# Weight splits one unit ahead, and light experts' gate and up products with heads and rests in one stationary operand

## The chip, the cores and the metric

One Trainium2 chip, one NeuronCore of it. The time is the device time of one execution in microseconds (us); three runs of the kernel before gave 1384.66 to 1387.67, median 1385.17.

## What is computed

Two layers of a hybrid encoder on 256 positions of width 1024, all in float32. Each layer has a token mixer (sliding-window attention beside a linear recurrence, one input and one output projection), a residual with layer norm, a channel mixer, and a second residual with layer norm. The channel mixer is a dense SwiGLU in layer 0 and an eight-expert SwiGLU with two experts per position in layer 1:

```python
def swiglu(x, w_gate, w_up, w_down):
    return (jax.nn.silu(x @ w_gate) * (x @ w_up)) @ w_down

def moe_swiglu(x, router_w, w_gate, w_up, w_down):
    logits = (xf @ router_w).astype(jnp.float32)
    top_vals, top_idx = lax.top_k(logits, TOP_K)
    top_w = jax.nn.softmax(top_vals, axis=-1)
    comb = jnp.sum(jax.nn.one_hot(top_idx, N_EXPERTS) * top_w[..., None], axis=1)
    for e in range(N_EXPERTS):
        ye = swiglu(xf, w_gate[e], w_up[e], w_down[e])
        out = out + comb[:, e:e + 1] * ye
```

Widths: dense hidden 2816, expert hidden 3584, model 1024.

## The kernel before

**Heads and rests.** TensorE (PE) multiplies in a reduced 32-bit form, so every operand is split in two: a head (rounded by ScalarE, ACT) and a rest (what VectorE, DVE, finds by subtracting the head). A product is three matmuls, head by head, head by rest and rest by head (`three`, L1446 to L1450).

**Weights.** All weights stream once, in 391 units of 1 MB (128 x 2048). SyncE (SP) issues one DMA per unit into one of 8 slots of `stage`, as soon as PE has finished with the unit eight before it (`unit_used`). ACT copies the unit's head into one of four slots of `head` (L540, `split` on ACT), which waits until PE has finished with the unit four before. DVE then writes the rest into the stage slot itself (L886, `split` on DVE). PE waits for that rest (`unit_ready`).

**Chunks.** A chunk is 256 hidden columns and takes three units: two halves of gate and up (8 blocks of 128 inputs), and one of down. The dense mixer has 11 chunks on two tiles of 128 positions. Each expert has 14 chunks (112 in all) on one tile of up to 128 gathered positions. For chunk c, PE turns the hidden block of c (`turn_hidden`, L1666), does gate and up of chunk c + 1 into a PSUM bank, and then down of chunk c. ACT applies silu to the gate half (L584), DVE multiplies with the up half (`hidden`, L928), PE turns it, ACT takes the head of the turned block (L589 or L745) and DVE its rest (L933 or L1293).

**Light experts.** Experts are handled in sets (0), (1, 2), (3, 4), (5, 6), (7). Places 1, 3, 5 and 7 hold the experts with few positions (at most 64, `LIGHT`); they are chosen at run time by small DVE steps (`ranks`, `first_units`, `ordered`, `overflow`) in the first chunks of place 0. Before the change only the down product of a light chunk is narrowed: the turned block's head and rest stand side by side as one 128-column stationary operand, so that down takes 8 matmuls and not 12 (`down_light`, L1697 and L1699); gate and up take 24 as in a heavy chunk. The positions of a set are gathered during the chunks 5 to 12 of the set before: four matmuls on PE (L1771), a gain and a head on ACT (L753, L763), a rest on DVE (L1310).

**Order.** Each engine's queue is written out by hand in the loops `experts` and `dense_chunks`, and engines wait for each other by semaphores. Per routed chunk c, ACT's queue before is: gather work, split of unit 3c + 3, head of the turned block, splits of 3c + 4 and 3c + 5, silu of chunk c + 1. DVE's is the same with rests, and `hidden` of c + 1 last.

## Time and profile before

| | |
|---|---|
| median of three runs | 1385.17 us |
| the profiled execution, its own time | 1385.23 us |
| its span, first to last instruction | 1383.5 us |
| PE, DVE, ACT busy | 96%, 82%, 68% of the span |
| mean granted TensorE clock | 0.986 of 2.4 GHz |
| moved by DMA | 421.8 MB, 305 GB/s over the span |
| first silu of the routed experts to the last | 412 to 1363 us |

Engine names are as above, with POOL for GpSimd. A matmul of 512 columns is recorded with about 0.39 us, but the next one starts 0.23 us later, since they are pipelined: PE's time is read from the starts. DMA's share is the mean busy share of 16 DMA engines. An idle time in square brackets stands in front of an instruction, with what ended it.

### The profile page before, as it was taken

How to read it: one execution, taken by the hardware profiler on the slowest of the kernel's cores; microseconds unless marked ns; L12 is line 12 of the kernel's file. 1: busy time of each engine (PE TensorE's matmuls, PEld its weight loads, DVE VectorE, ACT ScalarE, POOL GpSimd, SP SyncE). 2: the span in 40 equal slices, each digit the busy share in tenths (PEclk: the TensorE clock that was granted, in tenths of full speed). 3: DMA queues.
4: the chain of work that ended last, by engine and by line, in shares of the span. 5: the costliest groups of instructions: out<-in, count | busy, mean ns of one | idle time of the engine just before them, and what ended most of it. 6: DMA issues, size and time to landing. Idle time of an engine off the chain costs nothing.

```text
span 1383.5 us, 16731 instructions
## 1 busy us (share of the span) xinstructions
PE 1332.7 (96%) x6410; PEld 1081.0 (78%) x6410; DVE 1134.5 (82%) x1027; ACT 945.1 (68%) x962; POOL 68.5 (5%) x49
## 2 busy tenths in 40 slices
PE   9999999999989999999999999999999999999995
PEld 7877888879867778777788877788887778888774
DVE  6785755469779999888888998888889888888987
ACT  5656333356756778777777777777777887777774
POOL 2000500015001010000000000000000000000000
PEclk9999999999999999999999999999999999999998
DMA  9633655535327999999999999999999999999992
GB/s 353 253 137 133 223 183 184 191 142 183 126 104 289 346 349 369 367 374 359 364 375 377 367 373 367 357 374 374 375 363 384 371 375 370 377 374 367 388 378 80
DMA packets 59767, 421.82 MB, mean 305 GB/s; under 512 B 6896, under 2 KB 7056, under 8 KB 9504
## 3 DMA queue, kind: packets, MB, share of 16 engines
q1 hardware_dynamic: 57440, 413.16, 79.1%
q0 software_dynamic: 1856, 7.37, 1.5%
q8 instruction: 53, 0.87, 0.2%
q14 instruction: 34, 0.28, 0.1%
q10 hardware_dynamic: 384, 0.13, 0.0%
HBM read 418.02 MB, written 2.62 MB: 304 GB/s over the span
## 4 chain that ended last, share of the span: by engine, by line
PE 76%; DVE 13%; ACT 7%; DMA 2%; issue 2%; POOL 0%; SPq 0%; ACTq 0%; DVEq 0%
PE ps L1448 22%; PE ps L1450 22%; PE ps L1449 22%; DVE rest L886 9%; ACT head L540 5%; PE ps L1666 2%; PE ps L1699 1%; PE ps L1697 1%; PE ps L1771 1%; ACT xg_sum L753 1%; DMA rel_bias_by_distance<-rb_rows 1%; DMA bias<-rel_bias_by_distance 1%; PE ps L1541 1%; DVE st L1134 1%; PE ps L1514 1%
## 5 line engine op out<-in xcount | busy, mean ns | idle before, releaser
L886 DVE TENSOR_TENSOR rest<-stage,head 128x2048 fp32r<-128x2048 f32 x391 | 903.8, 2339 | 133.6 <-ACT head L540 133.5
L540 ACT ACTIVATE head<-stage 128x2048 fp32r<-128x2048 f32 x391 | 733.8, 1911 | 12.2 <-DMA stage<-units 9.9
L1448 PE MATMUL ps<-head,xg_head 128*128 128x512 f32 x896 | 363.0, 405 | 10.8 <-DVE rest L886 10.2
L1450 PE MATMUL ps<-head,xg_rest 128*128 128x512 f32 x896 | 350.2, 391 | 0.0
L1449 PE MATMUL ps<-rest,xg_head 128*128 128x512 f32 x896 | 349.9, 391 | 0.0
L1448 PEld LDWEIGHTS ps<-head,xg_head 128*128 128x128 f32 x896 | 168.4, 188 | 55.2 <-DVE rest L886 24.3
L1450 PEld LDWEIGHTS ps<-head,xg_rest 128*128 128x128 f32 x896 | 168.2, 188 | 36.4
L584 ACT ACTIVATE act_sb<-ps 128x256 f32<-128x256 f32 (+1 forms) x123 | 49.8, 405 | 209.7 <-PE ps L1450 209.7
L1449 PEld LDWEIGHTS ps<-rest,xg_head 128*128 128x128 f32 x896 | 168.9, 188 | 30.8
L1448 PE MATMUL ps<-head,hT_head 128*128 128x512 f32 x312 | 122.5, 393 | 3.3 <-DVE rest L886 3.3
L1450 PE MATMUL ps<-head,hT_rest 128*128 128x512 f32 x312 | 122.1, 391 | 0.0
L1449 PE MATMUL ps<-rest,hT_head 128*128 128x512 f32 x312 | 122.0, 391 | 0.0
L589 ACT ACTIVATE hT_head<-ps 128x256 fp32r<-128x256 f32 (+1 forms) x67 | 28.2, 421 | 113.9 <-PE ps L1666 113.0
L1448 PE MATMUL ps<-head,xT_head 128*128 128x512 f32 x240 | 95.8, 399 | 3.0 <-DVE hid L928 1.4
L1449 PE MATMUL ps<-rest,xT_head 128*128 128x512 f32 x240 | 94.2, 393 | 0.0
L1450 PE MATMUL ps<-head,xT_rest 128*128 128x512 f32 x240 | 94.2, 392 | 0.0
L1697 PE MATMUL ps<-head,hT_head 128*128 128x512 f32 x224 | 90.8, 405 | 0.7 <-DVE hT_head L1293 0.7
L1699 PE MATMUL ps<-rest,hT_head 128*64 128x512 f32 x224 | 88.3, 394 | 0.0
L1448 PEld LDWEIGHTS ps<-head,hT_head 128*128 128x128 f32 x312 | 58.7, 188 | 16.3 <-issue 4.5
L928 DVE TENSOR_TENSOR hid<-act_sb,ps 128x256 f32<-128x256 f32 (+1 forms) x123 | 54.2, 441 | 18.4 <-ACT act_sb L584 18.4
L1450 PEld LDWEIGHTS ps<-head,hT_rest 128*128 128x128 f32 x312 | 58.9, 189 | 12.4
L1449 PEld LDWEIGHTS ps<-rest,hT_head 128*128 128x128 f32 x312 | 58.9, 189 | 11.8
(246 smaller groups left out, 1320.4 us busy)
## 6 DMA issues: line engine op xcount, KB each, us to landing
stage<-units SPq DMA_DIRECT2D x391, 1024.0 KB, 6.4
ln_rows<-ln_g POOLq DMA_DIRECT2D x4, 512.0 KB, 5.5
ln_rows<-ln_b POOLq DMA_DIRECT2D x4, 512.0 KB, 7.4
rel_bias_by_distance<-rb_rows POOLq DMA_DIRECT2D x1, 1536.0 KB, 12.3
xT_in<-x_channels SPq DMA_DIRECT2D x2, 512.0 KB, 6.8
xa<-x SPq DMA_DIRECT2D x1, 1024.0 KB, 23.4
bias<-rel_bias_by_distance POOLq DMA_DIRECT2D x1, 1024.0 KB, 12.1
out<-xa SPq DMA_DIRECT2D x4, 256.0 KB, 2.0
```

What stands on the lines that cost most here:

```text
L540: act.activation(head[:, k % HEAD_SLOTS, :], stage[:, k % STAGE_SLOTS, :], ACT.Copy).then_inc(head_ready, 1)
L584: act.activation(act_sb[:, 0:banks, :], ps[:, 0:banks, 0:FC], ACT.Silu).then_inc(act_ready, 1)
L589: act.activation(turned_head(g)[:, :, 0:banks * P], ps[:, bank, :].rearrange("p (k s) -> p k s", k=2)[:, :, 0:banks * P], ACT.Copy).then_i ...
L753: act.activation(xg_sum[:, k, 0:n], gathered(again, s, k), ACT.Identity, scale=vec(1, "ln1_g", k), bias=vec(1, "ln1_b", k)).then_inc(xg_ga ...
L886: dve.tensor_tensor(rest[:, k % STAGE_SLOTS, :], stage[:, k % STAGE_SLOTS, :], head[:, k % HEAD_SLOTS, :].bitcast(F32), ALU.subtract).then ...
L928: dve.tensor_tensor(hid[:, 0:banks, :], act_sb[:, 0:banks, :], ps[:, 0:banks, FC:2 * FC], ALU.mult).then_inc(hid_ready, 1)
L1448: pe.matmul(dst, lhs_head, rhs_head, start=start, stop=False, skip_group_check=True)
L1449: pe.matmul(dst, lhs_head, rhs_rest, start=False, stop=False, skip_group_check=True)
L1450: return pe.matmul(dst, lhs_rest, rhs_head, start=False, stop=stop, skip_group_check=True)
L1666: last = pe.transpose(ps[:, bank, f * SEQ + i * P:f * SEQ + (i + 1) * P], hid[:, i, f * P:(f + 1) * P], ident[:, :])
L1697: pe.matmul(ps[:, 4 + h, :], turned_light(g)[:, f, :], wh, start=(start and f == 0), stop=False, skip_group_check=True)
L1699: last = pe.matmul(ps[0:HALF_CAP, 4 + h, :], turned_light(g)[:, f, 0:HALF_CAP], wr, start=False, stop=(stop and f == 1), skip_group_check= ...
```

## The change

Four things are done. **One unit ahead:** in the routed experts, ACT and DVE split each weight unit one place earlier, so that silu of chunk c + 1 stands behind the splits of 3c + 5 and 3c + 6, and an extra split stands ahead of the first one. **Light gate and up:** the rests of a light expert's gathered positions go into the upper 64 columns of `xg_head`, and gate and up become 16 matmuls (128 columns with the weight's head, 64 with its rest). The upper 64 output rows then hold the corrections. ACT copies them down to `lower_half`, PE adds them to the lower rows by a product with an identity (`fold`, between the two halves of the down product of the chunk before), and only then ACT does silu, on 64 rows. `hidden` and the turning work on 64 rows too. **Ranking:** the small DVE steps move behind `hidden` of the next chunk and are spread out. **Dense start:** gate and up of the first chunk, its silu and its `hidden` go tile by tile. The semaphore count of `hidden` gets one more step for that (`gated_count`).

```diff
+            def silu_by_tile(used):
+                for i in range(TT):
+                    if i < TT - 1:
+                        act.wait_ge(tile_gated, i + 1)
+                    else:
+                        act.wait_ge(unit_used, used)
+                    act.activation(act_sb[:, i, :], ps[:, i, 0:FC], ACT.Silu).then_inc(act_ready, 1)
+
+            def silu_light(used, c):
+                act.wait_ge(unit_used, used)
+                if c == LIGHT_CHUNKS[0]:
+                    act.wait_ge(count_taken, 1)
+                act.activation(lower_half[:, :], ps[HALF_CAP:P, 0, :], ACT.Copy).then_inc(lower_taken, 1)
+                act.wait_ge(folded, light_count(c))
+                act.activation(act_sb[0:HALF_CAP, 0, :], ps[0:HALF_CAP, 0, 0:FC], ACT.Silu).then_inc(act_ready, 1)
...
                 split(k0 + 2)
+                split(k0 + 3)
                 silu(k0 + 2, 1)
                 for c in range(MOE_CHUNKS):
...
                     if c < MOE_CHUNKS - 1:
-                        split(k0 + 3 * c + 3)
+                        split(k0 + 3 * c + 4)
...
                     if c < MOE_CHUNKS - 1:
-                        split(k0 + 3 * c + 4)
                         split(k0 + 3 * c + 5)
-                        silu(chunk_gated(k0, c + 1), 1)
+                    if c < MOE_CHUNKS - 2:
+                        split(k0 + 3 * c + 6)
+                    if c < MOE_CHUNKS - 1:
+                        if light(again, c + 1):
+                            silu_light(chunk_gated(k0, c + 1), c + 1)
+                        else:
+                            silu(chunk_gated(k0, c + 1), 1)
...
+            RANKING = ((half_numbers,), (compare,), (ranks, lambda: ordered(pos_by, pos)), (), (first_units,),
+                       (lambda: ordered(comb_by, comb[:, :, 1:]),), (), (overflow,))
...
+                    if p in LIGHT and not again:
+                        last = dve.tensor_tensor(xg_head[:, s % 2, k, upper_cols], xg_sum[:, k, lower_cols],
+                                                 xg_head[:, s % 2, k, lower_cols].bitcast(F32), ALU.subtract)
...
-                    if not again and c == 0:
-                        ranks()
-                    if not again and c == 1:
-                        first_units()
-                        ordered(pos_by, pos)
-                    if not again and c == 5:
-                        ordered(comb_by, comb[:, :, 1:])
-                    if not again and c == 7:
-                        overflow()
...
+                    if not again and c < len(RANKING):
+                        for part in RANKING[c]:
+                            part()
...
+            def gate_up_by_tile(k, half, ready=None):
+                unit_ready(k)
+                for i, tok in enumerate(TILES):
+                    if ready:
+                        ready(i)
+                    for kk in range(4):
...
+            def gate_up_light(k, half, c):
+                s, a = SET_OF[c // EXPERT_CHUNKS]
+                unit_ready(k)
+                for kk in range(4):
+                    n = 4 * half + kk
+                    wh, wr = (r[:, kk * 512:(kk + 1) * 512] for r in unit(k))
+                    pe.matmul(ps[:, 0, :], xg_head[:, s % 2, n, a * CAP:(a + 1) * CAP], wh, start=(n == 0), stop=False,
+                              skip_group_check=True)
+                    last = pe.matmul(ps[0:HALF_CAP, 0, :], xg_head[:, s % 2, n, a * CAP:a * CAP + HALF_CAP], wr,
+                                     start=False, stop=False, skip_group_check=True)
+                last.then_inc(unit_used, 1)
+
+            def fold(c):
+                pe.wait_ge(lower_taken, light_count(c))
+                pe.matmul(ps[0:HALF_CAP, 0, :], ident_r[:, :], lower_half[:, :], start=False, stop=True,
+                          skip_group_check=True).then_inc(folded, 1)
...
+                    for h in range(2):
+                        if light(again, c):
+                            down_light(n, g0 + c, inside == 0, inside == EXPERT_CHUNKS - 1, h)
+                        else:
+                            down(n, g0 + c, inside == 0, inside == EXPERT_CHUNKS - 1, [(0, slice(0, P))], (h,))
+                        if h == 0 and next_light:
+                            fold(c + 1)
```

Where the instructions stand. The line numbers of the changed kernel differ from those before (L540 is L554 there, L886 is L925, L928 is L967 or L980).

ACT, in a light chunk that also gathers for the next set; before, from the silu of one chunk to the silu of the next:

```order
L584 ACTIVATE act_sb<-ps 128x256
L753 ACTIVATE xg_sum<-ps,par 128x256
L763 ACTIVATE xg_head<-xg_sum 128x256
L540 ACTIVATE head<-stage 128x2048
L745 ACTIVATE hT_head<-ps 128x2x64
L540 ACTIVATE head<-stage 128x2048 x2
L584 ACTIVATE act_sb<-ps 128x256
```

and ACT now, from the copy of the upper rows to the next one:

```order
L614 ACTIVATE lower_half<-ps 64x512
L616 ACTIVATE act_sb<-ps 64x256
L785 ACTIVATE xg_sum<-ps,par 128x256
L795 ACTIVATE xg_head<-xg_sum 128x256
L554 ACTIVATE head<-stage 128x2048
L777 ACTIVATE hT_head<-ps 128x2x64
L554 ACTIVATE head<-stage 128x2048 x2
L614 ACTIVATE lower_half<-ps 64x512
```

The rows look alike, but the split behind silu is now that of the unit for down (3c + 4), where it was that of the second gate and up half (3c + 3); the copy `lower_half` and its wait for PE are new.

PE, from the end of gate and up into down of a light chunk that gathers; before:

```order
L1448 MATMUL ps<-head,xg_head 128x512
L1449 MATMUL ps<-rest,xg_head 128x512
L1450 MATMUL ps<-head,xg_rest 128x512
L1771 MATMUL ps<-sel,xt_head 128x256 x2
L1771 MATMUL ps<-sel,xt_rest 128x256 x2
L1697 MATMUL ps<-head,hT_head 128x512
L1699 MATMUL ps<-rest,hT_head 64x512
```

and now:

```order
L1753 MATMUL ps<-head,xg_head 128x512
L1755 MATMUL ps<-rest,xg_head 64x512
L1888 MATMUL ps<-sel,xt_head 128x256 x2
L1888 MATMUL ps<-sel,xt_rest 128x256 x2
L1808 MATMUL ps<-head,hT_head 128x512
L1810 MATMUL ps<-rest,hT_head 64x512
...
L1762 MATMUL ps<-lower_half,ident_r 64x512
L1808 MATMUL ps<-head,hT_head 128x512
L1810 MATMUL ps<-rest,hT_head 64x512
```

Each block of gate and up has two matmuls where it had three, and the folding product (L1762) stands between the first four matmuls of down and the last four.

DVE at the first two routed chunks; before (L1241 to L1249 are `ranks`):

```order
L886 TENSOR_TENSOR rest<-stage,head 128x2048
L928 TENSOR_TENSOR hid<-act_sb,ps 128x256
L886 TENSOR_TENSOR rest<-stage,head 128x2048
L1241 TENSOR_SCALAR upper<-slots 128x128
L1242 TENSOR_TENSOR half_slots<-slots,upper 128x128
L1243 SCALAR_TENSOR_TENSOR key<-count,slots 128x7
L1245 TENSOR_TENSOR more_than<-key 128x49
L1248 TENSOR_REDUCE rank<-more_than 128x7
L1249 TENSOR_TENSOR is_rank<-rank,slots 128x49
L933 TENSOR_TENSOR hT_rest<-ps,hT_head 128x2x128
L886 TENSOR_TENSOR rest<-stage,head 128x2048 x2
L928 TENSOR_TENSOR hid<-act_sb,ps 128x256
```

and now:

```order
L925 TENSOR_TENSOR rest<-stage,head 128x2048 x2
L967 TENSOR_TENSOR hid<-act_sb,ps 128x256
L925 TENSOR_TENSOR rest<-stage,head 128x2048
L985 TENSOR_TENSOR hT_rest<-ps,hT_head 128x2x128
L925 TENSOR_TENSOR rest<-stage,head 128x2048 x2
L967 TENSOR_TENSOR hid<-act_sb,ps 128x256
L1293 TENSOR_SCALAR upper<-slots 128x128
L1294 TENSOR_TENSOR half_slots<-slots,upper 128x128
```

A second split stands ahead of the first `hidden`, and the ranking steps have left the place between a split and the rest of the turned block.

## Rows read from the trace of the kernel before

**Rows 1.** The page: PE's busy line, and the chain by engine.

```profile
PE 1332.7 (96%) x6410; PEld 1081.0 (78%) x6410; DVE 1134.5 (82%) x1027; ACT 945.1 (68%) x962; POOL 68.5 (5%) x49
...
PE 76%; DVE 13%; ACT 7%; DMA 2%; issue 2%; POOL 0%; SPq 0%; ACTq 0%; DVEq 0%
```

**Rows 2.** Stretches, experts 0, 1, 2, 5, 7: us, engines' busy, clock, DMA, GB/s.

```profile
412.00:542.60 130.60, 124.02 (x560) 100.21 (x561) 116.36 (x105) 94.78 (x88) 12.74 (x6) 0.99 0.89 337
542.60:662.60 120.00, 116.09 (x533) 90.08 (x532) 106.12 (x87) 93.55 (x90) 0.00 (x0) 1.00 0.97 365
662.60:781.70 119.10, 118.94 (x537) 97.50 (x536) 105.79 (x73) 87.75 (x72) 0.00 (x0) 1.00 0.98 374
...
1020.70:1137.90 117.20, 115.92 (x533) 89.79 (x532) 104.44 (x85) 91.77 (x91) 0.00 (x0) 1.00 0.98 373
...
1257.00:1363.00 106.00, 105.70 (x469) 81.48 (x468) 95.48 (x69) 80.07 (x68) 0.00 (x0) 1.00 0.88 343
```

**Rows 3.** Timeline of ACT, two silus in a heavy expert: start, us, instruction, [idle before].

```profile
944.97 0.39 ACT L584 ACTIVATE act_sb<-ps 128x256 f32<-128x256 f32 x1 [1.47 <-PE ps L1450]
...
953.39 0.39 ACT L584 ACTIVATE act_sb<-ps 128x256 f32<-128x256 f32 x1 [1.47 <-PE ps L1450]
```

**Rows 4.** Timeline of ACT, one gathering chunk of light expert 3.

```profile
849.12 0.39 ACT L584 ACTIVATE act_sb<-ps 128x256 f32<-128x256 f32 x1 [1.66 <-PE ps L1450]
849.60 0.57 ACT L753 ACTIVATE xg_sum<-ps,par 128x256 f32<-128x256 f32 x1
850.19 0.42 ACT L763 ACTIVATE xg_head<-xg_sum 128x256 fp32r<-128x256 f32 x1
850.52 1.90 ACT L540 ACTIVATE head<-stage 128x2048 fp32r<-128x2048 f32 x1
852.32 0.26 ACT L745 ACTIVATE hT_head<-ps 128x128 fp32r<-128x128 f32 x1
852.48 3.72 ACT L540 ACTIVATE head<-stage 128x2048 fp32r<-128x2048 f32 x2
857.85 0.39 ACT L584 ACTIVATE act_sb<-ps 128x256 f32<-128x256 f32 x1 [1.66 <-PE ps L1450]
```

**Rows 5.** Timeline of DVE, the same chunk.

```profile
850.53 0.42 DVE L928 TENSOR_TENSOR hid<-act_sb,ps 128x256 f32<-128x256 f32 x1
...
852.45 2.29 DVE L886 TENSOR_TENSOR rest<-stage,head 128x2048 fp32r<-128x2048 f32 x1 [1.17 <-ACT head L540]
854.66 0.28 DVE L1293 TENSOR_TENSOR hT_head<-ps,hT_head 128x128 fp32r<-128x128 f32 x1
```

**Rows 6.** Timeline of PE, the same chunk: first and last matmul of a half.

```profile
854.80 0.50 PE L1448 MATMUL ps<-head,xg_head 128*128 128x512 f32 x1 [0.44 <-DVE rest L886]
...
857.43 0.39 PE L1450 MATMUL ps<-head,xg_rest 128*128 128x512 f32 x1
```

**Rows 7.** Line L739: durations in ns, min/median/max (ACT, 512 columns from PSUM).

```profile
L739 ACT ACTIVATE ye_head<-ps,slot_w x16: 677/684/696, 544.7 to 1368.6; 128x512 fp32r<-128x512 f32 x16
```

**Rows 8.** Timeline of ACT, two silus of expert 7, which gathers nothing.

```profile
1290.65 0.39 ACT L584 ACTIVATE act_sb<-ps 128x256 f32<-128x256 f32 x1 [1.58 <-PE ps L1450]
...
1298.27 0.39 ACT L584 ACTIVATE act_sb<-ps 128x256 f32<-128x256 f32 x1 [1.65 <-PE ps L1450]
```

**Rows 9.** Timeline of PE at the dense mixer's second chunk.

```profile
122.74 0.50 PE L1448 MATMUL ps<-head,xT_head 128*128 128x512 f32 x1 [1.41 <-DVE hid L928]
```

**Rows 10.** Timeline of DVE: `hidden` of routed chunks 0 and 4.

```profile
412.41 0.42 DVE L928 TENSOR_TENSOR hid<-act_sb,ps 128x256 f32<-128x256 f32 x1 [0.16 <-ACT act_sb L584]
...
453.38 0.41 DVE L928 TENSOR_TENSOR hid<-act_sb,ps 128x256 f32<-128x256 f32 x1
```

**Rows 11.** Stretches of 3.4 us in expert 0, columns as in rows 2.

```profile
429.60:433.00 3.40, 1.55 (x7) 1.24 (x7) 3.40 (x2) 2.32 (x3) 0.00 (x0) 1.00 0.97 390
433.00:436.40 3.40, 3.40 (x11) 2.62 (x10) 3.13 (x3) 0.19 (x1) 0.00 (x0) 0.50 0.18 72
```

**Rows 12.** Line L540: ACT's idle time ahead of its 391 splits, us and times.

```profile
  DMA stage<-units: 9.9, 5
```

More of the change, by code:

```diff
@@ L370, in light, with light_count @@
             return not again and c // EXPERT_CHUNKS in LIGHT
+        LIGHT_CHUNKS = [c for c in range(MOE_CHUNKS) if c // EXPERT_CHUNKS in LIGHT]
+        def light_count(c):
+            return LIGHT_CHUNKS.index(c) + 1
         def weights_at(s):
@@ L1712, in dense, with tile_free @@
                 k0 = MIX_UNITS
-                for half in range(2):
-                    gate_up(k0 + half, half, xT_head, xT_rest, TILES, x_ready)
+                def tile_free(i):
+                    pe.wait_ge(hid_ready, i + 1)
+                gate_up(k0, 0, xT_head, xT_rest, TILES, x_ready)
+                gate_up_by_tile(k0 + 1, 1)
                 for c in range(DENSE_CHUNKS):
                     last = c == DENSE_CHUNKS - 1
-                    if not last:
-                        pe.wait_ge(hid_ready, c + 1)
+                    if c == 0:
+                        gate_up_by_tile(k0 + 2, 0, tile_free)
+                    elif not last:
+                        pe.wait_ge(hid_ready, gated_count(c))
                         gate_up(k0 + 3 * c + 2, 0, xT_head, xT_rest, TILES)
@@ L1855, in experts @@
                             pe.wait_ge(xg_ready, piece_of(again, s + 1, KD - 1) + 1)
-                        gate_up(k0 + 3 * c + 2, 0, *x_of(c + 1))
-                    if not last:
-                        gate_up(k0 + 3 * c + 3, 1, *x_of(c + 1))
+                        for half in range(2):
+                            if light(again, c + 1):
+                                gate_up_light(k0 + 3 * c + 2 + half, half, c + 1)
+                            else:
+                                gate_up(k0 + 3 * c + 2 + half, half, *x_of(c + 1))
+                    next_light = not last and light(again, c + 1)
                     if inside == 0 and e:
```

109 lines of the change are left out of this document (76 added, 33 removed).

## The prediction

> **What bounds the kernel now.** I read the page first. PE is busy 96% of the span and carries 76% of the chain; DVE and ACT together carry 20% of it [rows 1]. So somewhere PE waits for the two splitting engines, and the question is where. The stretches by expert answer it [rows 2]. Expert 2 is heavy: 119.1 us with PE busy 118.9. Expert 1 is light, has less PE work in down, and still takes 120.0 us, with PE busy 116.1 and its weight loads down from 97.5 to 90.1 us. Expert 3 is like expert 1, expert 5 takes 117.2. A light expert is therefore not bound by PE. The clock is at 1.00 in all of these, so it plays no part in them.
>
> In a heavy expert, two silus are 8.42 us apart [rows 3]. Thirty-six matmuls at 0.23 us, the spacing in rows 6, are 8.3 us and the two turnings 0.2: PE is full there, and nothing in this change takes a matmul from a heavy chunk.
>
> In a light, gathering chunk two silus are 8.73 us apart [rows 4], although 32 matmuls, the gather and the turning need about 8.0. Here is the loop. ACT does silu at 849.12, gain, head, and only then the split at 850.52 of the unit that holds the second gate and up half. DVE, idle for 1.17 us, takes its rest at 852.45, until 854.74 [rows 5]. PE, having waited, starts that half at 854.80 and its last matmul at 857.43 [rows 6]. Silu follows 0.42 later, at 857.85. So silu waits for a half that waits for a split that is queued behind silu: 1.40 + 1.93 + 2.35 + 2.63 + 0.42 = 8.73. Without a gather the same loop has no gain and head, and takes 7.62 us [rows 8].
>
> **One unit ahead and the light gate and up, taken together.** The split of the second half now stands ahead of silu, so that loop is cut. What is late next is ACT's own queue. From the start of silu to where its second pair of splits ends (with 0.10 overlap) it is busy 852.48 + 3.72 - 0.10 - 849.12 = 6.98 us [rows 4], and the gathered work is in that. In front of silu stands the new copy of 64 x 512 from PSUM. No such copy is in the trace; the nearest is 512 columns on 128 rows, 0.68 us [rows 7]. It may take as little as the 256-column silu (0.39) or as much as 0.68; I take 0.68, since the columns are the same. Then ACT waits for PE: 0.06 us is what PE needs from DVE's end at 854.74 to its start at 854.80; I take 0.12 because a stationary operand has to be loaded too. Then 0.42 from the folding matmul to silu, as from 857.43 to 857.85. The new period is 0.68 + 0.12 + 0.42 + 6.98 = 8.20 us, 0.53 less than 8.73. Behind the waiting ACT stand the split for down and the gather's gain; PE needs neither for another 4 us, and the wait is already in the 8.20. The fold stands on PE behind four matmuls of down (0.9 us), which run while ACT copies.
>
> Twenty-four light chunks gather (eight each in experts 1, 3 and 5): 24 x 0.53 = 12.7 us. Without a gather ACT's queue would be 7.08 (8.20 less 1.12), but DVE has three splits, hidden and a rest, 3 x 2.20 + 0.33 + 0.20 = 7.13 with the overlaps, and hidden stands behind two of the splits while ACT waits for the turned block. I take 7.5, near the present 7.62; the ends are 7.1 and 7.62. 32 chunks x 0.12 = 3.8 us (0 to 17). The light experts give **-16.5 us**. PE's saving itself (24 matmuls become 16, one fold comes on top: 7 x 0.23 = 1.6 us a chunk) counts for nothing beyond this, because PE is not what ends the chunk.
>
> The Trainium skill ("Perfetto Trace Analysis", section Identifying Performance Opportunities) says to improve the most-contended engine, and PE has the highest occupancy here. By it, 56 light chunks x 1.6 = 90 us would go, and the time would be near 1295. Rows 2 speak against that: expert 1 already has less PE work than expert 2 and takes longer.
>
> **Cover in heavy chunks.** hidden now stands behind splits that wait for the first half of gate and up to be done. Counted from PE's turning, that half is done after 0.2 + 12 x 0.23 = 3.0 us; ACT's last split then ends at 3.2 + 1.9 = 5.1, DVE's at 7.4, hidden at 7.8, and PE asks for it at 8.4, when down of the chunk before is done. So down covers it with 0.6 us to spare, and I cost it at nothing. If that cover were gone, each 0.1 us would cost 5.6 us over 56 heavy chunks.
>
> **Start of expert 0.** From hidden of chunk 0 to that of chunk 4 are 453.38 - 412.41 = 40.97 us [rows 10], for four chunks that PE could do in 4 x 8.42 + 0.8 (a turning of sel, slot weights) = 34.5. The ranking stands between splits there. Now a second split of 2.29 stands ahead of the first hidden (412.4 becomes 414.7), and the ranking comes behind hidden in small parts: 414.7 + 34.5 = 449.2, that is 4.2 earlier. The other ten chunks hold some more stall: 130.6 in all, against 14 x 8.42 + 8 gathers x 0.46 + 0.8 = 122.4, so 8.2 in sum at most, 4.0 left after this. POOL's work (12.7 us in this stretch) [rows 2] still falls on DVE, so I take a third, 1.3. **-5.5 us**, between -2 and -8.2.
>
> **Dense start.** PE stands 1.41 us for hidden of the first chunk [rows 9]. Tile by tile, the first tile's silu and hidden run while PE does the second tile (2.7 us), and the second's while PE does the first tile of the next unit: **-1.4 us**. The dense chunks after that are PE's, so it stays.
>
> **What is paid.** The last chunk has copy, wake-up and fold, 1.2 us, partly behind down of the chunk before: **+0.4**. DMA: 42 units of 1.049 MB are 44.0 MB; expert 2 moved 374 GB/s at a share of 0.98, so about 382 when full, or 115.3 us an expert. Light experts at 120.0 - 8 x 0.53 - 6 x 0.12 = 115.0 are right there. ACT hardly ever waits for a DMA before the change (9.9 us in five waits) [rows 12], but one unit ahead means each unit is wanted a third of a chunk, 2.8 us, sooner. I take **+2 us**, between 0 and 8.
>
> The clock: a gathering light chunk leaves PE 8.20 - (25 x 0.23 + 0.46 + 0.2) = 1.8 us of rest, most of it in one piece ahead of the turning. In expert 0, a stretch with PE busy 1.55 of 3.40 us was followed by one at a clock of 0.50, 1.2 GHz [rows 11]. Such a stretch costs at most half of its 3.4 us, 1.7, and some 0.4 is slack; 1.3 each. I take three falls, **+4 us**, between 0 and 24 x 1.3 = 31.
>
> **Sum.** -16.5 - 5.5 - 1.4 + 0.4 + 2 + 4 = -17.0 us, against the profiled execution's 1385.23 (span 1383.5; its time is within 0.1 of the median of the three runs). **1368.2 us.**
>
> **Rivals.** *All cover holds, no fall of the clock, no wait for DMA, all stalls of expert 0 gone:* -16.5 - 8.2 - 1.4 + 0.4 = -25.7, 1359.5. For it: the clock stood at 1.00 through all light experts. *DMA becomes the bound:* expert 1 moved 365 at 0.97, 376 when full, 117.1 us an expert; then experts 1 and 3 give 2.9 each, expert 5 gives 0.1 and expert 7 nothing: 1385.2 - 5.9 - 5.5 - 1.4 + 0.4 = 1372.8. For it: a share of 0.97 to 0.98 already. Against: units land well before ACT takes them. *The fold gives back what the split ahead gained:* if copy, wake-ups and fold take 0.53 more than 1.22, silu is as far apart as before, the light experts give nothing, and the time is 1378.7 without falls of the clock, some 1383 with three. *Slower, by the clock:* PE's rest in the light chunks lowers the clock again and again. At 1.3 us each, 16 falls (21/1.3) eat the whole gain; one in every second light chunk is 28 x 1.3 = 36, 1385.2 - 21 + 36 = 1400. For it: the rest of 1.8 us is as long as the 1.85 us that PE did not work in rows 11. Against: the first half of gate and up follows in every chunk.
>
> **How the numbers follow.** A measurement of this kernel can tell about 0.2%, 2.8 us, from no change. Forecast (1362 to 1376) 0.50; all cover 0.15; DMA 0.12; fold gives back 0.13, of which 0.07 lies within 0.2%; slower by the clock 0.08; the skill's rule 0.01; something faster that I don't see 0.01. Faster 0.50 + 0.15 + 0.12 + 0.06 + 0.02 = 0.85, same 0.07, slower 0.08. The range goes from 1357 (all cover, and a little from chunks without a gather) to 1381 (fold gives back).
>
> **What would show it.** Right: silus 8.2 apart in gathering light chunks and about 7.5 elsewhere; ACT with a wait of some 0.5 ahead of silu that PE's fold ends; hidden of routed chunk 4 about 36.7 us after the time 412.4; no stop of PE at the dense second chunk; heavy experts still at 119 us. Wrong: ACT's splits waiting for DMA in light experts, a granted clock below 1.00 there, heavy chunks above 8.42, or light chunks as far apart as before with another instruction in front of silu.

## The result, and the profile after

| | before | after |
|---|---|---|
| median, runs beside each other | 1384.73 us (7 runs) | 1379.29 us (7 runs, 1375.95 to 1381.58) |
| ratio | | 0.9953, 95% interval 0.994 to 0.9967 |
| the profiled execution, its own time | 1385.23 us | 1376.52 us |
| its span | 1383.5 us | 1374.7 us |
| mean granted TensorE clock in it | 0.986 | 0.977 |

The change is 5.4 us faster, inside the range, of the sign that was forecast, but a third of the 17.0 us that were forecast. The profiled execution is 2.8 us under the median; the other six have mean clocks of 0.972 to 0.979.

The page of the changed kernel, PE's busy line and the chain by engine (before: [rows 1]):

```profile
PE 1285.2 (93%) x6018; PEld 983.5 (72%) x6018; DVE 1138.0 (83%) x1052; ACT 983.7 (72%) x1020; POOL 66.7 (5%) x49
...
PE 67%; DVE 22%; ACT 7%; issue 2%; DMA 2%; POOL 0%; ACTq 0%; DVEq 0%; POOLq 0%
```

Experts 0, 1, 2, 3, 5 and 7 after, from the first silu of each; columns as in [rows 2]:

```profile
411.53:541.93 130.40, 124.09 (x558) 100.62 (x558) 119.60 (x114) 96.88 (x88) 11.02 (x6) 0.97 0.90 336
541.93:658.80 116.87, 102.55 (x436) 65.72 (x437) 105.61 (x95) 100.51 (x104) 0.00 (x0) 0.99 0.98 379
658.80:778.38 119.58, 118.95 (x536) 96.62 (x534) 107.23 (x73) 89.76 (x73) 0.00 (x0) 1.00 0.97 371
778.38:896.68 118.30, 104.57 (x436) 66.73 (x437) 106.03 (x95) 100.78 (x104) 0.00 (x0) 0.97 0.96 372
...
1016.03:1134.62 118.59, 106.14 (x436) 67.30 (x437) 104.34 (x85) 99.43 (x104) 0.00 (x0) 0.96 0.96 372
...
1253.81:1355.73 101.92, 92.45 (x376) 56.59 (x376) 94.27 (x68) 86.80 (x80) 0.00 (x0) 1.00 0.90 356
```

PE has some 100 matmuls fewer in a light expert. Expert 1 is 3.2 us shorter and expert 7 4.1 us, but expert 5 is 1.4 us longer, and the clock, 1.00 in all light experts before, is 0.96 to 0.99 in three of them. Expert 0 kept its 130.4 us, at 0.97. Stretch by stretch the span's 8.8 us come from: start to the end of the dense mixer -2.1, mixer and router of layer 1 +1.6 (a stretch that takes 124.6 to 128.3 us in the profiles of the runs below, whose code is the same there), expert 0 -0.2, light experts -7.5 (463.2 to 455.7), heavy ones +0.8, behind the last silu -1.5 (rounded, so they add up to -8.9).

ACT in two gathering chunks of light expert 1 after (timeline: start, us, instruction, [idle before]; before: [rows 4]):

```profile
608.16 0.60 ACT L614 ACTIVATE lower_half<-ps 64x512 fp32r<-64x512 f32 x1
609.29 0.38 ACT L616 ACTIVATE act_sb<-ps 64x256 f32<-64x256 f32 x1 [0.54 <-PE ps L1762]
609.57 0.55 ACT L785 ACTIVATE xg_sum<-ps,par 128x256 f32<-128x256 f32 x1
610.15 0.42 ACT L795 ACTIVATE xg_head<-xg_sum 128x256 fp32r<-128x256 f32 x1
610.48 1.89 ACT L554 ACTIVATE head<-stage 128x2048 fp32r<-128x2048 f32 x1
612.28 0.26 ACT L777 ACTIVATE hT_head<-ps 128x128 fp32r<-128x128 f32 x1
612.43 3.71 ACT L554 ACTIVATE head<-stage 128x2048 fp32r<-128x2048 f32 x2
616.17 0.60 ACT L614 ACTIVATE lower_half<-ps 64x512 fp32r<-64x512 f32 x1
617.78 0.38 ACT L616 ACTIVATE act_sb<-ps 64x256 f32<-64x256 f32 x1 [1.02 <-PE ps L1762]
```

ACT runs without a gap from one copy to the next; its only idle time is the wait for the folding product, 0.54 and 1.02 in turn. Copies are 8.01 apart here and silus 8.49; over the gathering chunks without a fall silus are 8.0 and 8.5 apart in turn (7.8 and 8.45 in expert 5), 8.2 on average. That is the loop of the forecast.

What the forecast had too small is here. PE around one fall of the clock in expert 5, and two stretches of it:

```profile
1056.77 0.40 PE L1810 MATMUL ps<-rest,hT_head 128*64 128x512 f32 x1
1058.94 0.31 PE L1769 MATMUL ps<-ident,hid 64*128 64x64 f32 x2 [1.78 <-DVE hid L980]
...
1060.45 0.63 PE L1753 MATMUL ps<-head,xg_head 128*128 128x512 f32 x1
1060.88 0.63 PE L1755 MATMUL ps<-rest,xg_head 128*64 128x512 f32 x1
```

```profile
1056.48:1059.89 3.41, 1.63 (x8) 0.91 (x8) 3.41 (x3) 2.38 (x3) 0.00 (x0) 1.00 0.99 418
1059.89:1063.31 3.42, 3.42 (x10) 2.25 (x8) 3.22 (x3) 2.32 (x2) 0.00 (x0) 0.50 0.88 367
```

PE rests 1.78 us ahead of the turning; then, for 3.4 us, the clock is at 0.50 (1.2 GHz) and matmuls start 0.43 apart and not 0.23. The chunk takes 10.4 us. There are six such stretches in the light experts, and none in those of the kernel before. The chunk shown is the first in which PE gathers; its rest is the longest of a light expert, 1.8 to 2.1 us, and two of the six falls stand behind such a rest. The other four stand behind one of 1.4, which comes in every second gathering chunk.

In expert 0, PE's two stops, and DVE and POOL beside the second one (timeline):

```profile
414.51 0.41 PE L1778 MATMUL ps<-ident,hid 128*128 128x128 f32 x2 [3.02 <-DVE hid L967]
...
445.36 0.53 PE L1778 MATMUL ps<-ident,hid 128*128 128x128 f32 x2 [2.21 <-issue]
```

```profile
442.27 2.21 DVE L1322 COPY pos_by<-pos 128x2 f32<-128x2 f32 x1
...
445.10 0.16 DVE L1396 COPY slot_w<-ps 128x1 f32<-128x1 f32 x1
```

```profile
442.01 2.43 POOL L536 TENSOR_TENSOR xa<-xa,ln_rows 128x1024 f32<-128x1024 f32 x1 [15.36 <-DVE hid L967]
```

The first stop comes from the extra split ahead of `hidden` (before, PE waited 1.02 there). At the second, PE waits for the slot weights, a copy that stands behind ranking steps; one of these, a copy of 128 x 2, ends with POOL's addition. Behind either stop the clock is at 0.50 for 3.4 us.

### The profile page after: what moved, and what is told of

It is laid out like the page before. It is cut to its first block, busy times and chain, and to the rows that moved or that the text cites. A ratio compares the mean times of both kernels' runs of the same rounds, so it can differ in the third digit from the quotient of the medians.

```text
span 1374.7 us, 16145 instructions
## 1 busy us (share of the span) xinstructions
PE 1285.2 (93%) x6018; PEld 983.5 (72%) x6018; DVE 1138.0 (83%) x1052; ACT 983.7 (72%) x1020; POOL 66.7 (5%) x49
## 4 chain that ended last, share of the span: by engine, by line
PE 67%; DVE 22%; ACT 7%; issue 2%; DMA 2%; POOL 0%; ACTq 0%; DVEq 0%; POOLq 0%
DVE rest L925 17%; PE ps L1517 16%; PE ps L1519 16%; PE ps L1518 16%; ACT head L554 5%; PE ps L1753 4%; PE ps L1755 4%; PE ps L1778 1%; PE ps L1808 1%; PE ps L1888 1%; DMA rel_bias_by_distance<-rb_rows 1%; PE ps L1810 1%; DMA bias<-rel_bias_by_distance 1%; PE ps L1762 1%; PE ps L1610 1%
## 5 line engine op out<-in xcount | busy, mean ns | idle before, releaser
L925 DVE TENSOR_TENSOR rest<-stage,head 128x2048 fp32r<-128x2048 f32 x391 | 905.9, 2333 | 117.1 <-ACT head L554 116.8
L554 ACT ACTIVATE head<-stage 128x2048 fp32r<-128x2048 f32 x391 | 741.6, 1910 | 55.1 <-PE ps L1519 40.4
L1753 PE MATMUL ps<-head,xg_head 128*128 128x512 f32 x448 | 186.4, 416 | 0.0
L1517 PE MATMUL ps<-head,xg_head 128*128 128x512 f32 x448 | 182.0, 406 | 0.0
L1755 PE MATMUL ps<-rest,xg_head 128*64 128x512 f32 x448 | 180.6, 403 | 0.0
L1519 PE MATMUL ps<-head,xg_rest 128*128 128x512 f32 x448 | 176.6, 394 | 0.0
L1518 PE MATMUL ps<-rest,xg_head 128*128 128x512 f32 x448 | 176.5, 394 | 0.0
L1517 PE MATMUL ps<-head,hT_head 128*128 128x512 f32 x312 | 122.2, 392 | 0.0
L1519 PEld LDWEIGHTS ps<-head,xg_rest 128*128 128x128 f32 x448 | 85.3, 190 | 18.8
L1518 PEld LDWEIGHTS ps<-rest,xg_head 128*128 128x128 f32 x448 | 85.6, 191 | 16.4
L1808 PE MATMUL ps<-head,hT_head 128*128 128x512 f32 x224 | 96.5, 431 | 0.7 <-DVE hT_head L1354 0.7
L598 ACT ACTIVATE act_sb<-ps 128x256 f32<-128x256 f32 (+1 forms) x66 | 27.5, 417 | 72.0 <-PE ps L1519 72.0
L1755 PEld LDWEIGHTS ps<-rest,xg_head 128*64 128x64 f32 x448 | 62.1, 139 | 18.1
```

Of the source, the lines that this page charges most:

```text
L554: act.activation(head[:, k % HEAD_SLOTS, :], stage[:, k % STAGE_SLOTS, :], ACT.Copy).then_inc(head_ready, 1)
L598: act.activation(act_sb[:, 0:banks, :], ps[:, 0:banks, 0:FC], ACT.Silu).then_inc(act_ready, 1)
L925: dve.tensor_tensor(rest[:, k % STAGE_SLOTS, :], stage[:, k % STAGE_SLOTS, :], head[:, k % HEAD_SLOTS, :].bitcast(F32), ALU.subtract).then ...
L1517: pe.matmul(dst, lhs_head, rhs_head, start=start, stop=False, skip_group_check=True)
L1518: pe.matmul(dst, lhs_head, rhs_rest, start=False, stop=False, skip_group_check=True)
L1519: return pe.matmul(dst, lhs_rest, rhs_head, start=False, stop=stop, skip_group_check=True)
```

## Experiments

In the table, light is the time of experts 1, 3, 5 and 7 together, and falls are stretches of 3.4 us at a clock of 0.50 inside them; both come from the profiled execution, whose time can lie some us from the median.

| run | median, us | ratio to before, 95% | expert 0 | light | falls |
|---|---|---|---|---|---|
| before (profile) | 1385.17 | | 130.6 | 463.2 | 0 |
| changed | 1379.29 | 0.9953 (0.994 to 0.9967) | 130.4 | 455.7 | 6 |
| changed, again | 1374.23 | 0.9927 (0.9907 to 0.9947) | 130.3 | 453.9 | 5 |
| narrow gate and up, old split order | 1442.06 | 1.0407 (1.0392 to 1.0422) | 130.7 | 521.1 | 13 |
| split ahead, wide gate and up | 1376.89 | 0.9937 (0.9923 to 0.995) | 128.9 | 456.1 | 0 |
| changed + 6 products in the rest | 1383.7 | 0.999 (0.9981 to 0.9999) | 127.2 | 463.9 | 0 |
| changed + 3 products | 1368.28 | 0.9879 (0.9865 to 0.9893) | 127.3 | 447.3 | 0 |
| extra split behind hidden | 1372.53 | 0.9905 (0.9887 to 0.9923) | 128.2 | 455.6 | 7 |
| slot weights first | 1375.78 | 0.993 (0.9906 to 0.9954) | 127.1 | 457.3 | 7 |
| these two + gain between | 1361.96 | 0.9822 (0.9797 to 0.9848) | 128.0 | 447.4 | 7 |
| gain between | 1360.48 | 0.9822 (0.9809 to 0.9835) | 130.4 | 441.2 | 3 |
| gain between + 2 products | 1357.92 | 0.9805 (0.9791 to 0.9818) | 130.5 | 438.4 | 1 |
| + products in expert 0's stops | 1357.28 | 0.9796 (0.9781 to 0.9812) | 127.2 | 440.0 | 2 |

### The changed kernel again

> The changed kernel once more, unaltered, beside the following runs. It gives the reference time on the same chip and a second profile, which shows whether the falls of the clock and the stops of expert 0 come in the same places. Theory: stops of expert 0 (3.4 us ahead of the turning of chunk 0, 2.6 us ahead of that of chunk 3) are there again, since they follow from the order of the instructions; five to ten falls of the clock inside the light experts, not all in the same chunks; 1376 to 1382 us. Rival (the stops were an accident of one execution): expert 0 takes 127 us or less.

Experts 0, 3 and 5 of this execution (columns as in [rows 2]):

```profile
411.20:541.53 130.33, 124.07 (x558) 100.61 (x558) 119.62 (x114) 96.90 (x88) 11.02 (x6) 0.97 0.89 336
...
777.97:899.19 121.22, 107.72 (x436) 68.08 (x437) 106.38 (x95) 100.93 (x103) 0.00 (x0) 0.94 0.94 361
1018.34:1132.20 113.86, 100.56 (x436) 64.59 (x437) 103.74 (x85) 99.42 (x103) 0.00 (x0) 1.00 0.98 386
```

Expert 0 repeats itself, and the median of 1374.23 is below the 1376 to 1382 that were expected. The light experts do not repeat themselves: expert 5, with three falls and 118.59 us in the first execution, has none here and takes 113.86; expert 3 has four and not two, and takes 121.22 and not 118.30. That prices a fall without any edit: 4.73 / 3 = 1.6 us and 2.92 / 2 = 1.5 us. It also shows how far executions of one kernel differ by their falls alone.

### Each half alone

Without the split ahead (on ACT, and in the same way on DVE; no extra split at the start):

```diff
-                        split(k0 + 3 * c + 4)
+                        split(k0 + 3 * c + 3)
...
+                        split(k0 + 3 * c + 4)
                         split(k0 + 3 * c + 5)
-                    if c < MOE_CHUNKS - 2:
-                        split(k0 + 3 * c + 6)
```

> The changed kernel with the other part undone: ACT and DVE split in the order of the kernel before (the second gate and up half behind silu), while gate and up of the light chunks stay narrowed with copy and folding product; ranking and dense start as changed. Theory (without the split ahead, silu still waits for a half that waits for a split queued behind silu, and copy and fold come on top): 1.40 + 1.93 + 2.35 + 1.70 + 0.42 + 0.60 + 0.05 + 0.47 = 8.9 us between silus of gathering light chunks (kernel before: 8.73, changed: 8.0 and 8.46), a longer rest of PE (2.4 us), falls of the clock in at least every fourth light chunk, and a time of 1390 to 1405, slower than both kernels. Rival (the narrower gate and up brings a gain of its own, 0.9 us a chunk from the shorter second half): silus 8.0 or less apart, and 1379 or less.

ACT and PE around two chunks of expert 1 (timelines):

```profile
637.90 0.38 ACT L616 ACTIVATE act_sb<-ps 64x256 f32<-64x256 f32 x1 [1.19 <-PE ps L1758]
647.44 0.38 ACT L616 ACTIVATE act_sb<-ps 64x256 f32<-64x256 f32 x1 [1.32 <-PE ps L1758]
658.34 0.38 ACT L616 ACTIVATE act_sb<-ps 64x256 f32<-64x256 f32 x1 [1.17 <-PE ps L1758]
```

```profile
643.37 0.50 PE L1749 MATMUL ps<-head,xg_head 128*128 128x512 f32 x1 [2.06 <-DVE rest L923]
...
645.33 0.39 PE L1884 MATMUL ps<-sel,xt_head 128*128 128x256 f32 x2
...
645.87 0.47 PE L1804 MATMUL ps<-head,hT_head 128*128 128x512 f32 x1
...
646.95 0.45 PE L1758 MATMUL ps<-lower_half,ident_r 64*64 64x512 f32 x1
...
652.90 0.79 PE L1749 MATMUL ps<-head,xg_head 128*128 128x512 f32 x1 [2.06 <-DVE rest L923]
```

PE stops some 2.06 us in the gathering chunks for the second half's split, as in the old loop (0.44 in [rows 6]), and silus are 9.54 apart without a fall and 10.90 with one. Of the 58 us that the light experts lose against the kernel before, the thirteen falls are some 18 (an estimate, at 10.90 - 9.54 each). The direction was as the theory has it, the size worse than either side expected: the sum of 8.9 left out that gather and four matmuls of down stand ahead of the folding product on PE, and now lie in the loop (645.33 to 646.95).

With the split ahead, but 24 matmuls for gate and up:

```diff
-                            if light(again, c + 1):
-                                gate_up_light(k0 + 3 * c + 2 + half, half, c + 1)
-                            else:
-                                gate_up(k0 + 3 * c + 2 + half, half, *x_of(c + 1))
+                            gate_up(k0 + 3 * c + 2 + half, half, *x_of(c + 1))
```

> The changed kernel with one part undone: gate and up of a light chunk take 24 matmuls again, without the copy of the upper rows and without the folding product; silu, hidden and turning work on 128 rows. The splits one unit ahead, the ranking and the dense start stay as changed. Theory A (the split ahead does the work; the narrower gate and up only takes work from an engine that does not end the chunk, and makes the rest that lowers the clock): PE is full, 32 x 0.23 + 0.46 + 0.2 = 8.0 us between silus in gathering light chunks (changed: 8.0 and 8.46 in turn, mean 8.23) and 7.6 elsewhere (changed: 7.5), no fall of the clock inside the light experts; against the changed kernel 24 x -0.2 + 32 x 0.1 - 6 x 1.3 = -9.4, some 1367 to 1371. Theory B (the narrower gate and up carries the gain, by shortening what silu waits for): silus 8.5 to 8.7 apart in gathering light chunks, and a time of 1381 or more.

```profile
541.14:657.74 116.60, 115.24 (x533) 90.19 (x532) 106.76 (x95) 95.34 (x91) 0.00 (x0) 1.00 0.99 379
...
1248.03:1355.38 107.35, 106.10 (x469) 81.59 (x468) 96.10 (x68) 79.99 (x67) 0.00 (x0) 1.00 0.88 339
```

Experts 1 and 7 (columns as in [rows 2]): PE is full, the clock stays at 1.00. The light experts take 456.1 us, as long as with the narrow gate and up and its six falls. At 1376.89 this kernel lies between the two medians of the changed one. So the split ahead brings what the change as a whole brings; the narrow gate and up earns 5.4 us in expert 7 and gives it back where it makes the clock fall. Theory A is right that no fall comes, but its 1367 to 1371 was too low: gathering chunks took 8.0 to 8.6 and not 8.0.

### The rest of PE, filled

Three (or six) products with a stationary operand of zeros, added to the open sum of down, behind each light chunk:

```diff
+                    if next_light and inside < EXPERT_CHUNKS - 1:
+                        fill_rest(3)
...
+            def fill_rest(times):
+                for _ in range(times):
+                    pe.matmul(ps[:, 4, :], zero_r[:, :], xt_head[:, 0, 0:512], start=False, stop=False,
+                              skip_group_check=True)
```

> The changed kernel, with one thing added: in every light chunk that is followed by another light one, PE does six more 512-column matmuls behind its down product, with a stationary operand of zeros and into the running sum of that product, so the result is the same. They take the place of PE's rest of 1.8 to 2.2 us ahead of the turning. Theory (that rest lowers the clock, and each fall costs about 1.3 us): the six falls to 0.50 that the profiled execution of the changed kernel has inside the light experts (585.45 to 1111.10) are gone, the granted clock rises from 0.977 to 0.983 or more, expert 5 falls from 118.6 to 116.5, and the time is 7 to 9 us lower than that of the changed kernel, 1368 to 1371, faster than the kernel before by 1.0% or more. Silus stay 8.0 to 8.5 apart in gathering light chunks. Rival 1 (the falls have another cause, or cost nothing because PE has slack): falls or not, the time stays at 1376 to 1380. Rival 2 (PE's slack is already used, the extra matmuls delay the turning): 56 x 0.1 us or more on top, 1382 or more.

Six: the clock rose to 0.987 with no fall in any light expert, and the time rose too, to 1383.7. PE (timeline):

```profile
606.66 1.53 PE L1770 MATMUL ps<-xt_head,zero_r 128*128 128x512 f32 x6
608.20 0.31 PE L1777 MATMUL ps<-ident,hid 64*128 64x64 f32 x2
...
615.15 1.53 PE L1770 MATMUL ps<-xt_head,zero_r 128*128 128x512 f32 x6
616.61 0.34 PE L1777 MATMUL ps<-ident,hid 64*128 64x64 f32 x2
```

The products are more than the rest holds. Turnings are 8.41 apart without a gap, and every gathering chunk takes that. So rival 2 held for the time and the theory for the clock.

> The changed kernel with three zero products per light chunk in PE's rest instead of the six of the run with a filled rest. With six, the clock stayed at 1.00 in all light experts, but PE became the bound: from turning to turning of a gathering chunk were 608.20 to 616.61 = 8.41 us without a gap. Three take 0.69 less, 7.7 us, which leaves about 0.5 us of rest. Theory (the falls come from the rest, and cost what the extra time of the chunks behind them says): at most two falls inside the light experts, silus 8.0 and 8.46 apart in turn, expert 5 at 115.5 to 116.5, and 6 to 9 us less than the changed kernel run beside it. Rival 1 (what the filling gives, the later turning takes): silus 8.4 apart throughout, and within 2 us of the changed kernel. Rival 2 (too little to hold the clock): as many falls as in the changed kernel.

Three, experts 0, 1, 3, 5 and 7 (columns as in [rows 2]):

```profile
410.93:538.18 127.25, 120.88 (x558) 98.28 (x559) 119.60 (x114) 96.88 (x89) 11.02 (x6) 1.00 0.90 345
538.18:653.67 115.49, 109.59 (x475) 72.13 (x476) 105.59 (x95) 100.77 (x104) 0.00 (x0) 1.00 0.98 383
...
773.18:888.44 115.26, 109.64 (x475) 72.09 (x476) 105.84 (x95) 100.69 (x104) 0.00 (x0) 1.00 0.98 382
1007.63:1121.48 113.85, 109.35 (x475) 71.97 (x476) 103.73 (x85) 99.59 (x104) 0.00 (x0) 1.00 0.99 385
1240.67:1343.38 102.71, 100.64 (x412) 63.36 (x413) 94.40 (x68) 86.88 (x81) 0.00 (x0) 1.00 0.90 352
```

In this execution the clock is at 1.00 in all experts and silus stay at 8.0 and 8.46 (expert 5, at 113.85, is below what was expected). The median is 1368.28, 6.0 us under the changed kernel run beside it (1374.23), with more work on PE. The light experts are at 447.3: the gain of the change without its falls is 463.2 - 447.3 = 15.9 us. The profiled execution, 1365.15 at a mean clock of 0.987, is the fastest of four; the others have 0.982 to 0.984, so the clock fell more often in them, and where is not recorded.

### The start of expert 0

The extra split behind the first silu and `hidden` (on DVE; on ACT alike):

```diff
-                split(k0 + 3)
                 hidden(g0, 1)
+                split(k0 + 3)
```

> The changed kernel with the extra split at the start of expert 0 (the fourth unit) put behind the first silu on ACT and behind the first hidden on DVE. Everything after it stands as changed. Theory (the extra split holds up the first hidden, and PE's stop of 3.4 us there brings a fall of the clock): hidden of routed chunk 0 comes 1.4 us earlier against the gather's end than in the changed kernel (it stood 2.7 us behind PE's last matmul at 411.11), PE stops about 2.0 us and not 3.4, the granted clock does not fall to 0.50 right behind it, and expert 0 takes 127.5 to 129 us and not 130.4. Rival (the delay only moves on, because the ranking and the additions on POOL hold up the next chunks anyway): hidden of chunk 4 stands as late as in the changed kernel, and expert 0 takes 130 us or more.

The slot weights ahead of the ranking:

```diff
+                    if not again and c == weights_at(0):
+                        slot_weights(again, 0)
                     if not again and c < len(RANKING):
```

> The changed kernel with DVE's one small copy of slot weights in expert 0 put ahead of the ranking steps behind hidden of chunk 3; in the changed kernel it stands behind five of them. Theory (PE's turning of chunk 3 waits for that copy, which waits for the ranking steps, one of which took 2.21 us beside an addition on POOL): PE's stop of 2.60 us at 442.75 to 445.36 shrinks to under 0.6, the fall of the clock at 445.5 goes, and expert 0 takes 126.5 to 128.5 us and not 130.4. Rival (the turning would wait for something else just as long, or the next split takes the delay, since the POOL addition holds up DVE wherever it is): the stop moves to the next turning or to a split, and expert 0 stays within 1 us of 130.4.

Both stops went, and others took their place. With the late split PE waits 1.13 us at the first turning, but 0.29, 1.63 and 1.08 in the next two chunks; with the slot weights first the 2.21 us turn into 1.78 at the next turning. Expert 0 took 128.2 and 127.1 us, which is inside what the two theories expected and not what the rivals did. Yet the run with three products, which leaves expert 0 as it is, has 127.25 there as well (127.20 with six): the same stops, and no fall behind them. With the slot weights first, the first stop stands as it was, 3.08 us, and no fall came behind it either; with the late split the same holds for the second, 2.22. From the first silu to `hidden` of chunk 5 are 48.1 us there, 49.1 with the late split, 48.0 with the slot weights first, 51.3 in the changed kernel. So the mechanism of the rivals held, that the delay moves on: beside an execution without falls the new order gains some 0.1 us or loses 0.9. The two falls are worth 3.1 (51.3 - 48.1), and that the edits kept them away is not shown. The medians of both runs lie within what separates the two medians of the changed kernel, or little below it.

### Versions that beat both kernels

ACT's gain and head of the gathered block, put into its wait for the folding product:

```diff
                 act.activation(lower_half[:, :], ps[HALF_CAP:P, 0, :], ACT.Copy).then_inc(lower_taken, 1)
+                s, j = set_and_chunk(c)
+                if gathers(s, j):
+                    xg_gain(again, s + 1, j - PIECES_AT - 1)
+                    xg_heads(again, s + 1, j - PIECES_AT - 1)
                 act.wait_ge(folded, light_count(c))
```

> The changed kernel with three alterations together: the extra split of expert 0 behind the first silu and hidden; the slot weights ahead of the ranking steps; and, in light chunks that gather, ACT's gain and head of the gathered block put between the copy of the upper rows and silu, where ACT waits 0.53 us for the folding product. Theory: the first two give what they gave alone, 3 to 7 us together; the third shortens ACT's queue from 8.2 to 7.6 or 7.7 us a chunk, and with it PE's rest to 1.2 us, so that fewer than three falls of the clock are left in experts 1, 3 and 5; these come to 115.3 to 116 us each, where the weight stream (382 GB/s, an estimate from the kernel before at a share of 0.98) becomes the bound. 1361 to 1367 us. Rival (silu and hidden now come 0.4 later in the chunk, and the turning with them, so the chunk is as long as before): gathering chunks stay at 8.2 on average, and the time is 1369 to 1372.

> The changed kernel with one alteration: in light chunks that gather, ACT's gain and head of the gathered block stand between the copy of the upper rows and silu, where ACT waits 0.53 us for the folding product. The start of expert 0 is as changed. Theory (ACT's queue sets the gathering chunk, and the wait in it is what the folding product costs): 7.5 and 8.05 us in turn, 7.8 on average where the clock is full, 24 x 0.45 = 10.8 us less than the changed kernel less what the clock takes: each fall costs 1.5 to 2.1 us, and there are as many as before, five to nine. 1364 to 1369. Rival (the gain seen with three alterations together came from the start of expert 0): 1372 or more.

ACT in one chunk of expert 1 with that alteration alone (timeline):

```profile
614.08 0.60 ACT L618 ACTIVATE lower_half<-ps 64x512 fp32r<-64x512 f32 x1
614.71 0.56 ACT L793 ACTIVATE xg_sum<-ps,par 128x256 f32<-128x256 f32 x1
615.30 0.42 ACT L803 ACTIVATE xg_head<-xg_sum 128x256 fp32r<-128x256 f32 x1
615.71 0.38 ACT L624 ACTIVATE act_sb<-ps 64x256 f32<-64x256 f32 x1
```

The wait is gone, silus are 7.5 to 8.1 apart in experts 1 and 3, and experts 1, 3 and 5 take 113 us. The alteration alone (1360.48) gives as much as with both edits of expert 0 (1361.96, spread from 1356.63 to 1366.13, with seven falls in the light experts to its three). That is more than the 1364 to 1369 expected of it, with three falls and not five to nine. With both edits the time came as expected, its parts did not: seven falls where fewer than three were expected, and experts 3 and 5 at 113.2 and 112.7 us, below the 115.3 at which the weight stream was to bound them.

> The same alteration, and two zero products per light chunk in PE's rest. Theory (PE's rest is what makes the clock fall, at whatever spacing of the chunks): no fall of the clock inside the light experts; experts 1, 3, 5 and 7 take 114, 113, 112.5 and 102 us, together 442 against 455.7 and 453.9 of the two profiles of the changed kernel; 1358 to 1362. Rival (two are too few to hold the clock at this spacing): falls as with the alteration alone, and 1364 to 1369. Second rival (the weight stream bounds a light expert at 115.3 us): 115 or more in experts 1, 3 and 5.

> The same once more, and ten zero products ahead of the turning of routed chunk 0 and eight ahead of that of chunk 3, in PE's two stops of expert 0, which stay as long as they are. Theory (the 130.4 us of expert 0 in both profiles of the changed kernel are 127.3 plus two falls of the clock of 1.5 us each behind these stops, 10.48 - 8.98 and 12.91 - 11.33 by the spacing of silus with and without a fall): the clock stays at 1.00 behind both stops, expert 0 takes 127.0 to 127.6, silus of its first chunks are 9.0 and 11.3 apart as in the execution without falls there. Against the kernel with two zero products alone up to 3 us less, none where that one has no falls there either. 1356 to 1361. Rival (the extra products delay the turnings): expert 0 takes 128.5 or more.

Experts 0, 1 and 5 of the last one (columns as in [rows 2]):

```profile
411.25:538.42 127.17, 124.86 (x576) 101.26 (x574) 119.65 (x114) 96.87 (x88) 11.06 (x6) 1.00 0.91 343
538.42:651.67 113.25, 108.02 (x462) 70.59 (x463) 105.94 (x95) 101.65 (x103) 0.00 (x0) 0.98 0.98 391
...
1003.34:1114.49 111.15, 106.25 (x462) 69.55 (x463) 103.73 (x85) 100.59 (x103) 0.00 (x0) 1.00 0.99 394
```

With products in the two stops of expert 0 the clock stays at 1.00 there, and it takes 127.17 and not 130.45, as the theory says; but executions without these products came to 127.2 too, so one profile does not show that they did it. With the gain between, all three falls in the light experts stand in the first chunk of an expert in which PE gathers; two products per light chunk leave one or two there, where none was expected. Experts 1, 3 and 5 go down to 111 to 113 us, so the stream of weights does not bound them at 115.3. The last kernel is 2.0% faster than the one before; the two with products cannot be told apart by time.

## Why the prediction was off

**What bounds the kernel: right.** The light experts hung on the loop from silu over a queued split back to silu. Split ahead alone takes 7.1 us from them; the narrow gate and up without it, with its copy and folding product, makes them 58 us longer.

**Light experts, -16.5: right without the clock.** 15.9 us measured in the run with three products, where no fall comes, 8.21 us a gathering chunk where 8.20 was forecast: the copy took 0.60 (0.68 taken), the wait behind it 0.54 or 1.02 (0.54 taken). Two misses in it cancel by luck. The gathering chunks gave 10.8 us and not 12.7, since those of expert 5, which gathers for one expert and not for two, were 8.45 apart before and not 8.73; the others gave 5.0 and not 3.8. With the falls 7.5 us are left.

**The clock, +4: a step that failed.** "I take three falls" at 1.3 us each. The profiled execution has six in the light experts, 455.7 - 447.3 = 8.4 us, and two in expert 0, 3.1 us, where the kernel before has one, at 433.0 [rows 11]. The median run is 2.8 us longer at a mean clock of 0.975, which points to about two more falls (an estimate). The price was near (1.4 to 1.6), the count was not, and falls behind stops in expert 0 were not counted at all. The rival "slower, by the clock" named the mechanism and the place, and was given a chance of 0.08. One of the prediction's own signs of being wrong, a granted clock below 1.00 in the light experts, is what came. The reason given against that rival, that the first half of gate and up follows in every chunk, did not keep the falls away. Nor did the clock of 1.00 before the change say anything of them: there PE's idle time was 0.44 us [rows 6], not 1.4 to 2.1. The Trainium skill ("TensorE: Matmul & The Clock Gate", section HAM oscillation — how this bites in real kernels) tells of a loop whose waits in every turn make the clock fall again and again. This trace agrees in kind, though most turns here keep their clock.

**Expert 0, -5.5: failed as well.** -0.2 measured. The step is "414.7 + 34.5", four chunks at PE's pace behind the first `hidden`. From `hidden` of chunk 0 to that of chunk 4 are 40.5 us, and 37.5 without the falls. The 3.0 above 34.5 are PE's second stop, for the slot weights behind the ranking steps: silus are 11.33 apart there without a fall, where 8.42 was reckoned. The other 3.0 are the two falls. So the forecast had the extra split in its sum, but neither that the moved ranking would stop PE nor that a PE stopped for 2 to 3 us could run at half its clock afterwards. Without falls expert 0 takes 127.25, 3.3 less than before; but the kernel before has a fall there too, so like for like the gain is some 1.8 us (an estimate, at 1.5 for that fall), short of the bound of -2.

**Dense start, -1.4:** the stop is gone, and the stretch from the mixer's end to the last dense silu is 1.8 us shorter. **Heavy experts, 0:** +0.8 in three. **Last chunk, +0.4:** -1.5 behind the last silu, since `hidden` follows 0.41 later (1.36 before) and half of the down product already stands ahead of silu. **DMA, +2:** nothing. ACT waits 6.6 us for DMAs in five waits ([rows 12]: 9.9), and expert 5 ran at 394 GB/s in the fastest version, above the 382 that was worked out as full; the rival of a DMA bound is refuted for the 115.3 and 117.1 us that it gave. The DMA share there is 0.99; whether DMA bounds that version, no run shows. The rival of the fold is refuted too: copy and wait come to 1.14 and 1.62 us in turn, on average 0.16 above the 1.22 reckoned and not 0.53. The Trainium skill ("Perfetto Trace Analysis", section Identifying Performance Opportunities) says to improve the most-contended engine. The prediction took that for PE by its busy matmuls, and 90 us would have gone; the measurement decides, 5.4. For TensorE that section judges the headroom by the share of the peak work done and by the busy share of the weight loads; the second is 78% here, below DVE's 82% [rows 1].

**The shortfall.** In the profiled execution 8.7 us went where 17.0 were forecast. Of the 8.3 that lack, expert 0 is 5.3 and the clock in the light experts 4.4; the small terms come out 1.4 better. The median lacks 3.3 more: its execution is 2.8 slower, and the kernel before beside it 0.5 faster.

## What to carry to other kernels

An edit that frees an engine which did not set the pace gives it a rest, and on PE the rest itself has a price: count the rests that an edit makes, and not only the falls that the old trace shows. Compare the same stretch with and without a fall before judging an edit by its time; here two edits of expert 0 seemed to gain 2 to 3 us that runs without them had as well. A rest can be filled with harmless products, but with fewer than it holds (1368.28 with three, 1383.7 with six), and here it was better still to take away a wait that makes the chunk long (1360.48).

## What the runs showed of the hardware

The same stop does not always bring a fall. In the run with three products PE stops in expert 0 as in the changed kernel, and the clock stays (stretches, columns as in [rows 2]):

```profile
410.57:413.98 3.41, 0.33 (x3) 0.04 (x1) 3.41 (x4) 2.18 (x2) 0.00 (x0) 1.00 0.99 377
413.98:417.39 3.41, 3.41 (x16) 2.85 (x17) 3.02 (x3) 2.33 (x3) 0.00 (x0) 1.00 0.33 137
```

It stood 0.5 us earlier in the execution than in the first profile of the changed kernel, and 0.2 earlier than in the second, and both of these have the fall. The same stop of 3.0 to 3.1 us is in eight of the profiles: four have a fall behind it (changed, changed again, gain between, gain between + 2 products), four have none (six products, three products, slot weights first, wide gate and up). What decides is not shown by these runs. With three or six products of zeros in PE's rest no fall came in the light experts, in one profiled execution each.

DVE's copy of 128 x 2 took 2.21 us beside an addition on POOL; in the kernel before, where no addition ran beside it, the same copy took 0.16, and with the slot weights first 0.17. The Trainium skill ("Perfetto Trace Analysis", section Optimizing Scalar/DVE Operations) says that the two engines share a read port, so that moving work between them might not help. These rows agree that one holds up the other.
